# Sharing one of six closing normalisation steps between ScalarE and GpSimd, halving the last one, and storing its end from ScalarE's queue

**Profiler page.** One profiled execution on the slowest core, in us unless ns is written; L12 is line 12 of the kernel. 1 busy time (PEld: TensorE's weight loads), 2 busy tenths in 40 slices (PEclk: granted clock), 3 DMA queues, 4 the chain that ended last, 5 costly groups with the idle time before them and its releaser, 6 DMA issues.

```text
span 2276.0 us, 26579 instructions
## 1 busy us (share of the span) xinstructions
PE 2164.1 (95%) x10773; PEld 1366.1 (60%) x10773; DVE 1074.7 (47%) x1704; ACT 377.8 (17%) x953; POOL 138.1 (6%) x144
## 2 busy tenths in 40 slices
PE   6999999999999999999999999999998988889997
PEld 2389974467899999999987753333332222223223
DVE  6188998776778678676663430111001110102114
ACT  3011110012444432101001221011100000000002
POOL 0001100013111110000000000100000000000000
PEclk9999999999999999999999999999999999999999
DMA  9955554343432434445464389999999999999997
GB/s 385 427 217 198 198 210 158 153 156 117 185 149 111 185 129 168 185 157 199 162 259 153 127 308 421 420 428 426 428 427 428 427 422 428 427 428 423 427 425 302
DMA packets 54878, 647.84 MB, mean 285 GB/s; under 512 B 6214, under 2 KB 6760, under 8 KB 10216
## 3 DMA queue, kind: packets, MB, share of 16 engines
q1 hardware_dynamic: 52568, 637.66, 68.6%
q10 hardware_dynamic: 2192, 8.52, 0.9%
HBM read 642.47 MB, written 3.69 MB: 284 GB/s over the span
## 4 chain that ended last, share of the span: by engine, by line
PE 73%; DMA 19%; DVE 3%; DVEq 2%; issue 1%; ACT 1%; ACTq 0%; POOL 0%; SPq 0%; POOLq 0%
PE PS L943 27%; DMA ring<-in_w_gate_up 14%; PE PS L1632 10%; PE PS L1675 7%; PE PS L801 5%; PE PS L1426 4%; PE PS L1120 3%; PE PS L1410 2%; PE PS L1593 2%; DMA ring<-in_w_ada 2%; PE PS L1107 2%; DMA ring<-in_w_down 1%; PE PS L1716 1%; PE PS L790 1%; DMA ring<-in_w_down_last 1%
## 5 line engine op out<-in xcount | busy, mean ns | idle before, releaser
L1632 PE MATMUL PS<-ring,RF 128*48 128x512 f32 x1424 | 328.7, 596 | 46.1 <-DMA ring<-in_w_gate_up 44.4
L2537 DVE SCALAR_TENSOR_TENSOR GX<-ring,SM,GX 128x512 f32<-128x512 f32 x450 | 329.5, 770 | 17.4 <-issue 1.3
L1632 PEld LDWEIGHTS PS<-ring,RF 128*48 128x48 f32 x1424 | 89.6, 123 | 270.2 <-issue 186.7
L943 PE MATMUL PS<-RB,ring 128*128 128x192 f32 x1376 | 233.3, 327 | 0.8 <-ACT RE L1892 0.8
L943 PEld LDWEIGHTS PS<-RB,ring 128*128 128x128 f32 x1376 | 224.9, 190 | 6.9 <-ACT RE L1892 2.0
L3432 DVE TENSOR_TENSOR RB<-RB,PS 128x512 f32<-128x512 f32 x84 | 55.8, 686 | 348.5 <-PE PS L1593 348.4
L3437 DVE TENSOR_TENSOR GX<-RF,PS 48x512 f32<-48x512 f32 x32 | 22.1, 690 | 294.7 <-ACT RF L2193 262.8
L1675 PE MATMUL PS<-ring,RF 128*48 128x512 f32 x688 | 152.0, 594 | 3.9 <-DMA ring<-in_w_down 3.7
L943 PE MATMUL PS<-RE,ring 128*128 128x192 f32 x768 | 130.1, 326 | 0.0
L801 PE MATMUL PS<-ring,RB 128*128 128x512 f32 x288 | 126.9, 593 | 0.0
L943 PEld LDWEIGHTS PS<-RE,ring 128*128 128x128 f32 x768 | 124.9, 190 | 0.1
(11 more groups left out here) (473 smaller groups left out, 2988.3 us busy)
## 6 DMA issues: line engine op xcount, KB each, us to landing
ring<-in_w_gate_up SPq DMA_DIRECT2D x96, 2048.0 KB, 15.7
ring<-in_w_ada SPq DMA_DIRECT2D x48, 2048.0 KB, 9.2
ring<-in_w_down SPq DMA_DIRECT2D x40, 2048.0 KB, 15.8
ring<-in_w_in SPq DMA_DIRECT2D x38, 2048.0 KB, 8.4
ring<-in_w_gate_up SPq DMA_DIRECT2D x26, 1024.0 KB, 11.2
ring<-in_w_attn_o SPq DMA_DIRECT2D x8, 2048.0 KB, 8.0
ring<-in_w_out SPq DMA_DIRECT2D x8, 2048.0 KB, 8.2
GX<-in_w_gate_up SPq DMA_DIRECT2D x8, 2048.0 KB, 17.8
```

The costliest lines, as they stand in the source:

```text
L943: last = mm(bank(b, TH), w(k), x(k), start=start and k == 0, stop=k == kn - 1, skip_group_check=not start)
L1632: last = mm(bank(n, p0=64 * u, p1=64 * u + SLOTS), xeT[:, 0, kk, :] if first else x_cur[:, kk, :], part_of(home_of(at, 2 * i + u), k * FF ...
L2537: last = stt(out=acc[c], in0=w, scalar=cond[:, kk, c:c + 1], in1=acc[c], op0=ALU.mult, op1=ALU.add)
```

**Timings so far.**

| | us |
|---|---|
| time before, median of 3 runs | 2276.83 (2276.82 to 2277.99) |
| span of the profiled execution | 2276.0 |
| TensorE busy in it | 2164.1 (95%) |
| VectorE busy | 1074.7 (47%) |
| ScalarE busy | 377.8 (17%) |
| GpSimd busy | 138.1 (6%) |
| from 2260 to 2276: TensorE / VectorE / ScalarE / GpSimd busy | 2.21 / 11.80 / 2.17 / 3.00 |

**Computes.**

```python
def rms_norm(x, g):
    y = x * lax.rsqrt(jnp.mean(x * x, axis=-1, keepdims=True) + 1e-6)
    return y * g

def trunk_layer(x, mods, p, ctx_k, ctx_v):
    shift1, scale1, gate1, shift2, scale2, gate2 = mods
    h = modulate(rms_norm(x, p['g_pre_mix']), shift1, scale1)
    m, k, v = parallel_mixer(h, p, ctx_k, ctx_v)
    x = x + gate1 * rms_norm(m, p['g_post_mix'])
    h = modulate(rms_norm(x, p['g_pre_ffn']), shift2, scale2)
    f = expert_choice_ffn(h, p)                    # 16 experts, scattered back to the tokens
    x = x + gate2 * rms_norm(f, p['g_post_ffn'])   # the steps of this case
    return x, k, v
```

**Modification.** The first 1024 columns of tile 2 are no longer finished by VectorE: ScalarE multiplies them by `rstd` in place, then GpSimd adds them to `res`. Tile 2's other 1024 columns are finished by VectorE in two steps of 512. The gate product of the fourth block of tile 2 is made before tile 1 is finished. The first half of tile 2 and its third quarter are stored from SyncE's queue, in this order, the fourth quarter from ScalarE's.

```diff
@@ SyncE
                 for h in range(2):
                     hs = slice(h * (D // 2), (h + 1) * (D // 2))
-                    sp.wait_ge(y_ready, 2 * m + h + 1)
+                    if m < 2:
+                        sp.wait_ge(y_ready, 2 * m + h + 1)
+                    elif h == 0:
+                        sp.wait_ge(y_step, 3)
+                    else:
+                        hs = slice(2 * NC_, 3 * NC_)
+                        sp.wait_ge(y_ready, 5)
                     sp.dma_start(dst[:, hs], res[:, m, hs]).then_inc(out_done, 16)
-            sp.wait_ge(out_done, 16 * (2 * MT + 2))
+            sp.wait_ge(out_done, 16 * (2 * MT + 3))
@@ ScalarE
                 squares(3)
+                act.wait_ge(roots, MEAN_Y + 3)
+                A(f_g[:, 2, 0:2 * NC_], f_g[:, 2, 0:2 * NC_], ACT.Copy, scale=rstd[:, 2:3]).then_inc(y_step, 1)
+                act.wait_ge(y_ready, 6)
+                act.dma_start(y_sample[P:2 * P, 3 * NC_:D], res[:, 2, 3 * NC_:D]).then_inc(out_done, 16)
@@ GpSimd
                 g_.tensor_tensor(rstd[:, m:m + 1], smx[:, m:m + 1], neghalf[:, m:m + 1],
                                  ALU.pow).then_inc(roots, 1)
+            pool.wait_ge(y_step, 2)
+            g_.tensor_tensor(res[:, 2, 0:2 * NC_], f_g[:, 2, 0:2 * NC_], res[:, 2, 0:2 * NC_], ALU.add).then_inc(y_step, 1)
@@ VectorE
-            def finish(m, h):
-                hs = slice(h * (D // 2), (h + 1) * (D // 2))
-                if h == 0:
-                    dve.wait_ge(roots, MEAN_Y + m + 1)
+            def finish(m, hs):
                 stt(out=res[:, m, hs], in0=f_g[:, m, hs], scalar=rstd[:, m:m + 1], in1=res[:, m, hs],
                     op0=ALU.mult, op1=ALU.add).then_inc(y_ready, 1)
@@
             last_gate(3, 0)
-            finish(0, 0)
+            dve.wait_ge(roots, MEAN_Y + 1)
+            finish(0, slice(0, D // 2))
             mean_root(2)
-            finish(0, 1)
-            for m in range(1, MT):
-                finish(m, 0)
-                last_gate(3, m)
-                dve.drain()
-                finish(m, 1)
+            finish(0, slice(D // 2, D))
+            last_gate(3, 2)
+            dve.wait_ge(roots, MEAN_Y + 2)
+            finish(1, slice(0, D // 2))
+            last_gate(3, 1)
+            dve.drain()
+            finish(1, slice(D // 2, D))
+            dve.wait_ge(roots, MEAN_Y + 3)
+            finish(2, slice(2 * NC_, 3 * NC_))
+            finish(2, slice(3 * NC_, D))
```

More of the change, by code:

```diff
@@ L308, in build @@
                              "e_acc"))
-        y_half = sem("y_half")
+        y_step = sem("y_half_scaled_added")
         sumsq4, diag2_ready, g2_bc, g2_used, y_ready = (
@@ L1737, in last_scatter @@
                     if c == 3:
-                        pe.wait_ge(y_half, 1)
+                        pe.wait_ge(y_step, 1)
                     for m in range(MT):
@@ L3520, in _ @@
             V.tensor_copy(ye[64:64 + SLOTS, 3, 2 * P:NC_], bank(B_DOWN[3][1], 2 * P, p0=64, p1=64 + SLOTS))\
-                .then_inc(y_half, 1)
+                .then_inc(y_step, 1)
             last_sum(3, 0)
```

**Forecast.** The prediction took VectorE to set the end, with TensorE done. A gain of 1.2 to 1.8 us was to be taken back by the stores, with the new chain inside its slack, giving 2276.8 us, range 2275.6 to 2278.4.

**Effect.** The edit hardly moved the run time (+0.13%).

The changed kernel took 2278.86 us, the median of 21 runs (2277.13 to 2281.9), against 2275.87 us for the kernel before (21 runs, 2274.31 to 2277.99). The ratio is 1.0013 with a 95% interval of 1.0007 to 1.0018: slower by 3.0 us, 1.6 to 4.1. Some executions are a few us longer than others in the part that nothing was changed in, so the two profiled spans, 2276.0 and 2276.1 us, say nothing of the difference. In these two executions the last six scatter matmuls start at 2259.39 us before and at 2256.74 after. So the closing stage is read from that point on: it takes 16.61 us before (2259.39 to 2276.0) and 19.36 after (2256.74 to 2276.1).

The account below looks back on a forecast made before the run.

Parts of the forecast that it names:

- lose a step of 1.20 us: Closing stage: one 128x1024 step leaves VectorE, which then finishes at about 2271.7 us; alone worth 1.2 to 1.8 us.
- costed for itself: New chain after the third root: GpSimd's addition of 1024 columns, estimated 2.3 us, chain ending near 2270.7, slack 1.6 us.
- strongest way to slower: GpSimd's add and VectorE's SBUF steps hold each other up; add doubles or VectorE loses 2.3 us: 2278.5 us; no own chance.
- stretches beside VectorE: GpSimd's roots beside VectorE: the same root took 0.55 us once and 1.52 later.
- the stores take back the rest: End of kernel: 1.57 MB still to leave from 2271.2 us at 401 GB/s, ending at 2276.0 to 2276.1, as before.
- 0.8 us to the first byte: Final stores: data flows about 0.8 us after a step ends, then 3.9 us of flow, then 0.9 to 1.0 empty.
- tile 1's second half end at 2270.4: Closing stage: second half of the middle tile done near 2270.4 us, with data flowing from 2271.2.
- the queue does not matter: Final stores: placed nearer together they go no faster, whatever queue they are on; no size given.
- no measurable change: Whole kernel: 2276.8 us expected, with chance 0.97 of staying within 0.2% (4.6 us).

**Why the prediction was wrong.**

The changed kernel took 2278.86 us where the kernel before takes 2275.87. The main cause of the 3.0 us is that GpSimd's addition of 1024 columns, which reads two operands from SBUF, kept VectorE out for nearly its whole length. A gate step of 512 columns with two SBUF operands took 2.84 us in place of 0.68, on the path that sets the end. With the addition replaced by memsets of the same columns, GpSimd just as busy, the step took 0.68 us and the closing stage was 2.14 us shorter. With nothing but a dead addition put into the kernel before, the same step took 2.83 us and that kernel ran 2.5 us longer, its closing stage 2.10.

Point by point, with times counted from the start of the last scatter matmuls (2259.39 us in the trace of the kernel before, 2256.74 in that of the changed one):

- The forecast had VectorE lose a step of 1.20 us and end that much sooner. The step went, but VectorE's end moved from 13.49 us to 14.40, by +0.9. The gate step's 2.16 us came on top and took more than the step had given. This is the step of the prediction that failed: the addition was costed for itself (2.3 us forecast, 2.34 measured, 2.21 without its wait), and what it takes from VectorE stood at nothing in the sum. With the addition replaced by memsets VectorE did end 1.23 us sooner, at 12.26.
- The forecast's "strongest way to slower" named this very mechanism, VectorE and GpSimd holding each other up on SBUF, and 2278.5 us for it, but left it out of the sum and just outside the range. That case came about, at 2278.86, above the range's upper end of 2278.4. That the two times lie so close is in part luck. The forecast started from 2276.83, the median of three runs, where 21 runs give 2275.87, and its case was 1.7 us above the forecast time, less than the 2.3 us of blocking that it named. The measured rise is 3.0.
- The forecast saw that GpSimd stretches beside VectorE: it read two lengths of the root, 0.55 and 1.52 us, as a delay for GpSimd alone. The trace of the kernel before held more, in the steps beside the roots:

```profile
2262.31 0.68 DVE L3495 TENSOR_TENSOR RB<-RB,PS 128x512 f32<-128x512 f32 x1
2263.20 0.68 DVE L3499 TENSOR_TENSOR RE<-RB,RE 128x512 f32<-128x512 f32 x1
2263.36 0.93 POOL L2414 TENSOR_TENSOR SM<-SM 128x1 f32<-128x1 f32 x1 [0.34 <-DVE SM L3505]
2265.29 2.47 DVE L3511 SCALAR_TENSOR_TENSOR RA<-RE,SM,RA 128x1024 f32<-128x1024 f32 x2
```

  The short root, from 2262.47, runs beside a step that takes one operand from PSUM (`PS`) and one from SBUF. The root of 0.93 us ends 0.41 after a gate step, which reads two from SBUF and ends at 2263.88. The one of 1.52 us, from 2265.45, ends 0.40 after the first of a pair of steps with two SBUF operands, at 2266.57. So GpSimd was not slowed but shut out until the VectorE instruction was over. What shuts out one side can shut out the other, and it did, once GpSimd's instruction was long. The Trainium skill, SBUF — State Buffer, § Who interferes with whom, says that a VectorE instruction with two SBUF inputs contends with a GpSimd instruction that reads SBUF and not with one that only writes it, that the shared port pair is an exclusive lock, and that issue order decides who blocks. This case's traces agree: 2.84 us for the gate step beside the addition, 0.68 beside memsets, and 0.81 us of wait for a dead addition that came while a VectorE step was under way.
- The forecast had the stores take back the rest, so that nothing was left. Right in kind. From the end of VectorE's last step on tile 1 to the end of the span 6.28 us passed before and 6.29 in the changed kernel, though VectorE had 1.83 us less to do in it: 1.57 MB had to leave after that point in both. With one store of 512 KB taken out of the kernel with memsets it was 5.07. The most that an earlier end of VectorE could give here was the time in which the DMA engines wait for its last step, about 0.5 us in the kernel before:

```profile
2273.00:2274.00 1.00, 0.00 (x0) 0.00 (x0) 0.00 (x0) 0.00 (x0) 0.00 (x0) 0.50 0.48 184
```

  The forecast counted on that gain, to set it against the gate step that it moved ahead, and was off by 0.6 us. It had 0.8 us to the first byte, 3.9 of flow and 0.9 to 1.0 behind it. Measured were 0.84, then 4.10 of flow, 0.45 of a trickle (a DMA share of 0.07, about one of the 16 DMA engines) and 0.90 behind the last byte. From the first byte to the last 4.50 us passed before, the idle 0.5 among them, and 4.55 in the changed kernel. The rate falls from 410 to 379 GB/s over the windows, where 401 was reckoned with.
- The forecast had tile 1's second half end at 2270.4, which is 11.0 us after the last scatter, 0.7 later than before (10.33). With the addition replaced by memsets it ended after 10.93. The 0.60 us more come from tile 2's gate step, now ahead of it, and were in the forecast. With that gate step put back behind it they were gone (10.33). In the changed kernel it ended after 13.07.
- The forecast held that the queue does not matter. Right: with the last quarter stored from SyncE too the kernel took 2278.71 us and the closing stage 19.35 us, against 19.36. The Trainium skill, DMA: Bandwidth & Descriptors, § Issuing engines are not separate DMA queues, says that transfers started by different engines run on the same 16 DMA engines. This case agrees in so far as the second queue bought nothing.

The sum that holds, from the last scatter to the end: 16.61 us before, + 0.60 for the gate step moved ahead, + 2.16 for VectorE shut out, and nothing behind it, gives 19.37; measured 19.36. That is + 2.75 us, and the medians of the spans themselves differ by 2.7 (2274.0 in 33 runs of the kernel before, 2276.7 in 21 of the changed one). The time beyond the span, the run's time less its span, is 1.8 us in the runs of the kernel before and 2.2 in those of the changed kernel. These 0.4 us make it 3.1, against 3.0 between the medians. Why the time beyond the span grew stays open; the profile does not show what lies outside the span. It was 1.8 us in the single run with the gate step put back and 2.1 or more in all kernels with it ahead.

The change stayed within 0.2% (it is 0.13%), to which the forecast gave 0.97. Yet "no measurable change" is refuted by the interval of 1.6 to 4.1 us.

**What to carry to other kernels.**

Before work is given to GpSimd beside a busy VectorE, look at what both read: in these traces steps that read two operands from SBUF on both sides ran one after the other, so a 1.2 us step taken off VectorE for a 2.2 us one on GpSimd costs VectorE about 1 us net (0.9 here), whether or not anybody waits for GpSimd. When an engine's last steps each feed a store, find the bytes that remain to be stored and the time in which the DMA engines stand idle between them. Only that idle time can be had from a faster step, here 0.5 us of 1.83, and even that was lost again at the end of the stores. And compare closing stages from a common event near them, here the last scatter, since the two spans differed by 0.1 us where the kernels differed by 3.

**What the runs showed of the hardware that had not been expected.**

- GpSimd's addition got in ahead of VectorE's next step. In the changed kernel it was waiting from 2265.58, VectorE's step ended at 2265.71, and the gate step shown from 2265.62 came second, though elsewhere in this stage VectorE's steps follow each other at most 0.1 us apart where nothing holds them. The dead addition did the same: it waited from 2265.95 to 2266.76, and the gate step shown from 2266.68 came behind it.
- The span ended 0.85 to 1.0 us after the last byte in every kernel, whatever the size of the last store. What differs is how the stores end. In the kernel before the data flow at a share near 1 until 2275.05 and stop. In the kernels whose last two stores are of 256 KB a trickle follows for 0.4 to 0.5 us, at a share of 0.06 to 0.07. In the changed kernel its last five packets, of 2 KB, start 0.08 us apart and take 0.084 us each, one behind the other. With all stores from SyncE's queue the trickle was there too (0.50 us). In the kernel with only the last step split and its stores halved, VectorE's end came 0.13 us later and the last byte left 2.09 us after it in place of 2.17: that is how the smaller last store gained nothing. Whether the size of the stores or their shorter rows cause the trickle was not tried.
- ScalarE scaled 1024 columns in place in SBUF in 1.15 us while VectorE kept its 1.28 us for a step of 1024 beside it.
